# Four normalisations kept in PSUM, queries started on three tiles, and expert sums moved one step, in a two-layer recurrent trunk

## The chip, the cores and the metric

The kernel runs on one core of one Trainium2 chip. The metric is the device time of one launch in microseconds; the median of the runs is compared. The core has five engines: TensorE (PE, with its weight loads shown as PEld), VectorE (DVE), ScalarE (ACT), GpSimd (POOL) and SyncE (SP), which only starts transfers. Each engine works through its own queue in order and waits on semaphores.

## What is computed

Five tiles of 128 tokens (tile 0 is the prompt, tiles 1 to 4 are the sample) with 1024 features pass through two layers. Layer 0 has an mLSTM and retention mixer, layer 1 a Mamba-2 mixer; each is followed by a PEER mixer, which picks 16 of 16384 experts for each of 8 heads. Every one of the four sub-layers ends in the same normalisation, with a gate that is one row of 1024 numbers for the prompt and one for the sample:

```python
x = layer_norm(ALPHA * x + gate * mixer(x * (1 + scale) + shift), ln_g, ln_b)

def block(xb):                                  # PEER, for 128 tokens
    q = (xb @ w_q).reshape(128, 8, 2, 128)
    s = einsum('thcd,hcnd->thcn', q, sub_keys)
    sv, si = top_k(s, 16)                       # per half key
    ...                                         # 16 best of the 256 sums of pairs -> idx, g
    act = gelu(einsum('thkd,td->thk', u_tab[idx], xb))
    return einsum('thk,thkd->td', g * act, v_tab[idx])
```

## The kernel before

The program runs five stages one after the other: modulation and layer 0's mixer, PEER 0, layer 1's mixer, PEER 1, and the output. All five tiles of `x` stay in SBUF. PE is fed by the others through hand-written semaphores: `products` counts finished groups of matmuls, and every consumer has a counter of its own.

**A PEER stage** has four parts on PE. First `modulated` (L408) transposes the five tiles of `x` into PSUM, and ACT and DVE bring them back scaled and split each tile into a high part `hH` (ACT, L1631) and a low part `hL` (DVE, L1142, counted by `hl_ready`). Then come the queries (`peer`, L607): 16 groups, each of two halves of 320 columns (two and a half tiles), each product made of three matmuls of split operands (`split_products`, L590). Weights arrive in four `raw` buffers from SP, ACT rounds them to `wH` (L1610), and POOL makes the remainder `wL` (`low`, L1886, counted by `lo_u`). Third, the activations of all 16384 experts for all tokens (`act_block`) are written to DRAM through `abuf`; the prompt's own go to `prompt_acts`. Fourth come the values: 64 steps `m`, two to each of the 32 half-steps `hs`. In this part ACT makes `wH` (`high`) as soon as PE has finished step m-2, DVE makes `wL` (`low(m)`, L1260), and PE needs both for step m.

**The order of DVE in the value part** is written out (L1280 to L1293): `low(2*hs)`, `weigh(hs+1)` (activations times gates), some experts, `low(2*hs+1)`, `weigh_low(hs+1)`, some experts. The experts are the prompt's: for tile 0 the value rows are not computed for all experts but gathered. POOL fetches 128 activations, one column of `A0` each (`fetch_act`, L1900), and 128 value rows into four buffers `ubuf` (L1909): first 32 activations, then a row and an activation in turn. `add_expert(k)` (L1265) waits at every 32nd expert until 32 activations have landed, multiplies them by their gates, waits for its row, and adds. How many experts are added in a half-step follows from `share` (L1284): the first two are due in half-step 2, the last in half-step 30. When all 128 are added (`acc_done`), ACT loads the two rows of the normalisation into `ubuf[1]` and `ubuf[2]` (L1698, L1699).

**A normalisation** (`layer_norm`, L914 on DVE, L1479 on ACT, L1819 on POOL) goes tile by tile. DVE multiplies the mixer's result in PSUM by the gate row into `f` in SBUF (`gated`), adds `ALPHA * x`, makes the statistics and passes them to ACT for the root. Before it uses the root for the reciprocal `rstd` and the factor `nmr` (L939, L940), DVE multiplies the tile before by `ln_g` (L929, "scale" below) if ACT has normalised it. ACT then applies `rstd` and `nmr` (L1485). POOL adds `ln_b` to tiles 0 to 3 (L1823, "shift" below); for tile 4 DVE does it (L936), and then `x_ready` lets the next stage go on. The multiply into `f` also counts the PSUM banks free (`out_evac`, `oo_evac`, `v_evac`).

Of the kernel before, what the change touches and what calls it, by code (L numbers as in the profile page):

```python
# [10 lines left out]
NT = T // P  # L11
# [3 lines left out]
ALPHA = (2.0 * DEPTH) ** 0.25  # L15
# [50 lines left out]
def trunk(nc, a, o, upto):  # L66
# [237 lines left out]
    ln_stats, ln_factors, ln_normed, x_scaled, x_tile = (sem(n) for n in ("ln_stats", "ln_factors", "ln_normed", "x_scaled", "x_tile"))  # L304

    rows_moved, g_high, act0_gelu = sem("rows_moved"), sem("g_high"), sem("act0_gelu")
    a0_stored = [sem("a0_stored0"), sem("a0_stored1")]
    lo_u, lo_v, idx_ready, v_evac = (sem(n) for n in
        ("lo_u", "lo_v", "idx_ready", "v_evac"))
    gat_full = [sem(f"gat_full{i}") for i in range(NGAT)]  # L310
    a0_full = [sem(f"a0_full{i}") for i in range(4)]
    ab_full, gb_full = [sem("ab_full0"), sem("ab_full1")], [sem("gb_full0"), sem("gb_full1")]
# [43 lines left out]
    with ctx, nc.Block() as block:  # L356
# [3 lines left out]
        def _(pe):  # L360
# [235 lines left out]

            def feature_major_split(slot, m, pair):
                for half in range(2):
                    c = slice(half * HT, (half + 1) * HT)
                    for k in range(KD):  # L600
                        w = slice(k * SLICE + m * P, k * SLICE + (m + 1) * P)
                        last = split_products(PS[:, 2 * pair + half, 0:HT], wH[:, slot, w], wL[:, slot, w], hH[:, k, c], hL[:, k, c],
                                              k == 0, k == KD - 1)
                return last


            def peer(l):  # L607
                modulated(2 * l + 1)
                pe.wait_ge(hl_ready, NT * (l + 1))
                for m in range(2 * H_P):  # L610
                    g = l * 2 * H_P + m
                    if m % 2 == 0:
                        pe.wait_ge(lo_u, l * NU_T + m // 2 + 1)
                    if m >= 2:
                        pe.wait_ge(q_evac, g - 1)
                    done(feature_major_split(m // 2 % NSPLIT, m % 2, m % 2), ("pq", l, m))
                    if m == 0:
                        pe.wait_ge(keys_loaded, 16 * (l + 1))
                    pe.wait_ge(q_evac, g + 1)
                    if m >= 2:  # L620
                        pe.wait_ge(s_used, NT * (g - 1))
                    for t in range(NT):
                        b = 4 + 2 * (m % 2) + (t == NT - 1)
                        last = nc.tensor.matmul(PS[:, b, (t % 4) * P:(t % 4 + 1) * P], qb[:, m % 2, t * P:(t + 1) * P],
                                                keys[:, m, :], start=True, stop=True)
                    done(last, ("ps", l, m))
# [245 lines left out]
        def _(ve):  # L872
# [41 lines left out]
            def layer_norm(n, rows, gated):  # L914

                ve.wait_ge(rows_loaded, 48 * (n + 1))
                settle()
                for i in range(NT + 1):
                    if i < NT:
                        gated(i)  # L920
                        link(V.scalar_tensor_tensor(x[:, i, :], x[:, i, :], ALPHA, f[:, i, :], ALU.mult, ALU.add))
                        for c in range(2):
                            do(V.bn_stats(stat[:, 2 * i + c, :], x[:, i, c * 512:(c + 1) * 512]))
                        settle()
                        V.bn_aggr(mv[:, i, :], stat[:, 2 * i:2 * i + 2, :]).then_inc(ln_stats, 1)
                    t = i - 1
                    if t >= 0:
# [4 lines left out]
                        else:  # L932
# [3 lines left out]
                            V.tensor_tensor(x[:, t, :], x[:, t, :], rows[1], ALU.add).then_inc(x_ready, 1)  # L936
                    if i < NT:
                        ve.wait_ge(dev_ready, 2 + n * NT + i + 1)
                        link(V.reciprocal(rstd[:, i:i + 1], rstd[:, i:i + 1]))  # L939
                        V.scalar_tensor_tensor(nmr[:, i:i + 1], mv[:, i, 0:1], -1.0, rstd[:, i:i + 1], ALU.mult, ALU.mult).then_inc(ln_factors, 1)  # L940
                ve.wait_ge(x_ready, n + 2)

            def even():
# [174 lines left out]
                def gated(t):  # L1118
                    ve.wait_ge(products, at["eo", t])
                    V.tensor_tensor(f[:, t, :].rearrange("p (c d) -> p c d", c=2), PS[:, 2 * (t % 4):2 * (t % 4) + 2, :],  # L1120
                                    rowsB[:, 2 + (t > 0), :].rearrange("p (c d) -> p c d", c=2), ALU.mult).then_inc(out_evac, 1)
                    ve.wait_ge(out_evac, t + 1)

                layer_norm(0, [rowsB[:, 0, :], rowsB[:, 1, :]], gated)

            def peer(l):
# [138 lines left out]
                def add_expert(k):  # L1265
                    if k % 32 == 0:
                        c = slice(k, k + 32)
                        ve.wait_ge(a0_full[k // 32], 16 * 32 * (l + 1))
                        link(V.tensor_tensor(A0[:, c], A0[:, c], g0[:, c], ALU.mult))
# [10 lines left out]
                for hs in range(32):  # L1280
                    low(2 * hs)
                    if hs < 31:
                        weigh(hs + 1)
                    before, share = min(HK, max(0, 9 * (hs - 2) // 2)), min(HK, max(0, 9 * (hs - 1) // 2))  # L1284
                    while added < (share + before) // 2:
# [10 lines left out]
                def gated(t):  # L1296
                    if t == 0:
                        link(V.tensor_tensor(f[:, 0, :], acc0[:], rowsP[2], ALU.mult))
                    else:
                        ve.wait_ge(products, at["vt", l, t - 1])  # L1300
                        V.tensor_tensor(f[:, t, :].rearrange("p (c d) -> p c d", c=2), PS[:, 2 * t - 2:2 * t, :],
                                        rowsP[3].rearrange("p (c d) -> p c d", c=2), ALU.mult).then_inc(v_evac, 1)
                        ve.wait_ge(v_evac, l * 4 + t)

# [3 lines left out]
            def odd():  # L1308
# [107 lines left out]
                def gated(t):  # L1416

                    ve.wait_ge(products, at["oo", t])
                    V.scalar_tensor_tensor(f[:, t, :].rearrange("p (c d) -> p c d", c=2), PS[:, 2 * (t % 4):2 * (t % 4) + 2, :], ssq[:, t:t + 1],
                                           rowsO[:, 2 + (t > 0), :].rearrange("p (c d) -> p c d", c=2), ALU.mult, ALU.mult).then_inc(oo_evac, 1)  # L1420
                    ve.wait_ge(oo_evac, t + 1)

# [13 lines left out]
        def _(act):  # L1436
# [164 lines left out]
            def peer(l):  # L1601
# [46 lines left out]
                for b in range(N_KEYS):  # L1648
# [38 lines left out]
                    if b == N_KEYS - 3:  # L1687
                        weigh_high(0)
                for half in range(2):
                    act.wait_ge(a_stored[half], 16 * 32 * (l + 1))  # L1690
                load_gates(2 * l + 1, gate_rows)
                for hs in range(32):
                    if hs:
                        high(NU_T + 2 * hs)
# [108 lines left out]
        def _(pool):  # L1803
# [76 lines left out]
            def peer(l):  # L1880
# [19 lines left out]
                def fetch_act(k):  # L1900
                    G.indirect_dma_start(A0[:, k:k + 1], None, in_=acts, in_offset=bass.IndirectOffsetOnAxis(ap=idxA[:, k:k + 1], axis=0)  # L1901
                                         ).then_inc(a0_full[k // 32], 16)

# [245 lines left out]
```

## Time and profile before

| | us |
|---|---|
| median of 3 runs | 5341.34 (5338.39 to 5348.19) |
| the profiled execution | 5341.9 |
| its span, first to last instruction | 5340.2 |
| PE busy | 5007.7 (94% of the span) |
| weight loads busy | 4171.0 (78%) |
| DVE busy | 3170.6 (59%) |
| POOL busy | 1499.5 (28%) |
| ACT busy | 1436.8 (27%) |

1.7 us of the profiled execution lie outside its span. A share of busy time is a mean over stages: PE works nearly without a break in the long parts of PEER and stands in the short parts between stages, so what matters is where it stands and for whom. In a row of the timeline the columns are: start in us from the span's start, duration in us, engine, line, operation, output and inputs, count, and in brackets how long the engine had been idle and what ended that. An engine's name with a q (ACTq) is its queue issuing a transfer.

### The profile page before, as it was taken

The page shows a single profiled execution, that of the slowest core. Times are in us where ns is not written, and L with a number is a line of the kernel's source. Part 1 is how long each engine was busy: PE and PEld are TensorE (multiplying, and loading weights), DVE is VectorE, ACT ScalarE, POOL GpSimd, SP SyncE. Part 2 cuts the span into 40 slices and gives each one's busy share as a digit, 9 for nine tenths or more (in the row PEclk, how much of TensorE's full clock was granted, in tenths as well). Part 3 has the DMA queues.
Part 4 walks back from the last instruction along what each step waited for, and adds up shares of the span by engine and source line. Part 5 has one row for each costly group of instructions (what it writes and reads, how often), then busy time and mean ns, then how long its engine had stood idle before and what let it go on. Part 6 is the DMA issues. An engine that isn't in the chain of part 4 may idle for free.

```text
span 5340.2 us, 62753 instructions
## 1 busy us (share of the span) xinstructions
PE 5007.7 (94%) x26071; PEld 4171.0 (78%) x26071; DVE 3170.6 (59%) x5163; ACT 1436.8 (27%) x1788; POOL 1499.5 (28%) x839
## 2 busy tenths in 40 slices
PE   5999779999999989999899999989999999899997
PEld 3767678888888878888666678988888888788886
DVE  2162568927888156666455541379828884366666
ACT  0110022224444222222222222022224443222222
POOL 0020222332232274542011110023332223555531
PEclk8979889999999999999799999999999999999999
DMA  7141012334555578886210011012335554588873
GB/s 300 64 167 63 20 72 76 126 119 146 182 166 177 208 258 299 296 300 242 87 38 33 32 44 48 32 66 101 130 119 169 173 178 162 217 315 296 298 299 139
DMA packets 275268, 835.37 MB, mean 156 GB/s; under 512 B 24434, under 2 KB 157810, under 8 KB 214566
## 3 DMA queue, kind: packets, MB, share of 16 engines
q1 hardware_dynamic: 67104, 520.91, 25.8%
q10 hardware_dynamic: 162824, 176.07, 10.0%
q0 software_dynamic: 45056, 134.38, 7.4%
q8 instruction: 206, 3.38, 0.3%
q14 instruction: 78, 0.64, 0.0%
HBM read 674.40 MB, written 156.80 MB: 156 GB/s over the span
## 4 chain that ended last, share of the span: by engine, by line
PE 88%; DVE 6%; POOL 2%; DMA 1%; ACT 1%; issue 1%; SPq 0%; ACTq 0%; DVEq 0%; POOLq 0%
PE PS L593 20%; PE PS L594 20%; PE PS L595 20%; PE PS L742 3%; PE PS L438 3%; PE PS L855 3%; PE PS L833 3%; PE PS L498 3%; PE PS L662 2%; PE PS L817 2%; POOL A L1901 1%; PE PS L585 1%; DVE EP L1388 1%; DMA ring<-in_w_mod 1%; PE PS L739 1%
## 5 line engine op out<-in xcount | busy, mean ns | idle before, releaser
L1889 POOL TENSOR_TENSOR wL<-raw,wH 128x2048 fp32r<-128x2048 f32 x144 | 668.2, 4641 | 1541.1 <-ACT wH L1610 1541.1
L593 PE MATMUL PS<-hH,wH 128*128 128x512 f32 (+1 forms) x2560 | 964.6, 377 | 29.5 <-DVE hL L1142 28.5
L594 PE MATMUL PS<-hL,wH 128*128 128x512 f32 (+1 forms) x2560 | 960.9, 375 | 0.0
L595 PE MATMUL PS<-hH,wL 128*128 128x512 f32 (+1 forms) x2560 | 959.7, 375 | 0.0
L1610 ACT ACTIVATE wH<-raw 128x2048 fp32r<-128x2048 f32 x272 | 520.6, 1915 | 1055.5 <-PE PS L595 1047.2
L595 PE MATMUL PS<-wH,WL 128*128 128x512 f32 x2048 | 802.1, 392 | 0.0
L593 PEld LDWEIGHTS PS<-hH,wH 128*128 128x128 f32 x2560 | 484.0, 189 | 101.2 <-issue 29.2
L1263 DVE TENSOR_TENSOR wL<-raw,wH 128x2048 fp32r<-128x2048 f32 x128 | 293.3, 2291 | 449.6 <-ACT wH L1610 449.6
L595 PEld LDWEIGHTS PS<-hH,wL 128*128 128x128 f32 x2560 | 483.1, 189 | 82.7
L594 PEld LDWEIGHTS PS<-hL,wH 128*128 128x128 f32 x2560 | 483.9, 189 | 69.6
L1909 POOL DMA_INDIRECT ubuf<-in_v,idxV x256 | 361.6, 1412 | 574.0 <-DVE acc L1275 529.8
L595 PEld LDWEIGHTS PS<-wH,WL 128*128 128x128 f32 x2048 | 385.5, 188 | 86.2
L593 PE MATMUL PS<-wH,wideR 128*128 128x512 f32 x1024 | 405.8, 396 | 30.2 <-DVE wL L1263 29.2
L594 PE MATMUL PS<-wL,wideR 128*128 128x512 f32 x1024 | 404.2, 395 | 0.0
L594 PE MATMUL PS<-wL,WH 128*128 128x512 f32 x1024 | 398.5, 389 | 0.0
L593 PE MATMUL PS<-wH,WH 128*128 128x512 f32 x1024 | 398.3, 389 | 0.0
L1234 DVE TENSOR_TENSOR wide<-wide,PS 128x512 f32<-128x512 f32 x256 | 280.6, 1096 | 173.5 <-ACT wide L1646 173.5
L1275 DVE SCALAR_TENSOR_TENSOR acc<-ubuf,A,acc 128x1024 f32<-128x1024 f32 x254 | 325.6, 1282 | 44.8 <-DMA ubuf<-in_v,idxV 32.0
L1658 ACT ACTIVATE abuf<-PS 128x512 f32<-128x512 f32 x256 | 153.4, 599 | 722.0 <-PE PS L595 722.0
L1901 POOL DMA_INDIRECT A<-prompt_acts,idxA x256 | 293.2, 1145 | 143.6 <-issue 77.4
L1646 ACT ACTIVATE wide<-PS 128x512 f32<-128x512 f32 x256 | 275.1, 1075 | 193.3 <-PE PS L662 188.9
L594 PE MATMUL PS<-wL,hH 128*128 128x256 f32 x1024 | 289.7, 283 | 0.0
(349 smaller groups left out, 8107.8 us busy)
## 6 DMA issues: line engine op xcount, KB each, us to landing
raw<-in_u SPq DMA_DIRECT2D x128, 1024.0 KB, 6.5
raw<-in_v SPq DMA_DIRECT2D x128, 1024.0 KB, 4.9
expert_acts<-abuf ACTq DMA_DIRECT2D x128, 512.0 KB, 3.2
expert_gates<-wide ACTq DMA_DIRECT2D x64, 1024.0 KB, 6.5
wide<-expert_acts SPq DMA_DIRECT2D x64, 1024.0 KB, 5.7
ring<-in_w_mod SPq DMA_DIRECT2D x48, 1024.0 KB, 9.0
wide<-expert_gates SPq DMA_DIRECT2D x16, 2048.0 KB, 11.7
gb<-expert_gates SPq DMA_DIRECT2D x16, 2048.0 KB, 11.8
```

Source lines behind the costliest of these rows:

```text
L438: last = nc.tensor.matmul(PS[:, 2 * pair + half, 0:HT], w[:, k, m * P:(m + 1) * P], hT[:, k, half * HT:(half + 1) * HT], start=(k == 0), s ...
L593: nc.tensor.matmul(out, lhsH, rhsH, start=start, stop=False)
L594: nc.tensor.matmul(out, lhsH, rhsL, start=False, stop=False)
L595: return nc.tensor.matmul(out, lhsL, rhsH, start=False, stop=stop)
L1234: V.tensor_tensor(out, out, gates_[:, 1], ALU.add).then_inc(g_evac, 1)
L1263: V.tensor_tensor(wL[:, n % NSPLIT, :], raw[:, n % NRAW, :], wH[:, n % NSPLIT, :].bitcast(f32), ALU.subtract).then_inc(lo_v, 1)
L1275: V.scalar_tensor_tensor(acc0[:], ubuf[k % NGAT], A0[:, k:k + 1], acc0[:], ALU.mult, ALU.add).then_inc(acc_done, 1)
L1610: S.activation(wH[:, n % NSPLIT, :], raw[:, n % NRAW, :], ACT.Copy).then_inc(hi_ready, 1)
L1646: S.activation(gst[:, s, :, first:first + 4].rearrange("p i t -> p t i"), gates_[:, 0], ACT.Copy).then_inc(g_high, 1)
L1889: G.tensor_tensor(wL[:, n % NSPLIT, :], raw[:, n % NRAW, :], wH[:, n % NSPLIT, :].bitcast(f32), ALU.subtract).then_inc(lo_u, 1)
L1901: G.indirect_dma_start(A0[:, k:k + 1], None, in_=acts, in_offset=bass.IndirectOffsetOnAxis(ap=idxA[:, k:k + 1], axis=0)).then_inc(a0_full[ ...
L1909: G.indirect_dma_start(ubuf[k % NGAT], None, in_=vrows, in_offset=bass.IndirectOffsetOnAxis(ap=idxV[:, k:k + 1], axis=0)).then_inc(gat_ful ...
```

## The change

- **Normalisation.** The gate product is written back into the PSUM banks that it was read from (into `acc0` for tile 0 of PEER), and the addition of `ALPHA * x` reads it there; the banks are counted free by that addition, one instruction later than before. Reciprocal and `nmr` of tile i now stand ahead of the scale of tile i-1.
- **Queries.** The first half of the first query group waits for three tiles of `hL`, the second half for all five; before, the whole group waited for five.
- **Experts.** Activations are counted in groups of 16 on eight semaphores in place of groups of 32 on four. The experts' schedule is one half-step later: the first two are due in half-step 3, and of the last two, one stands before and one behind `low(63)` in half-step 31. The order of POOL's gathers is the same.
- **ACT in the value part.** The wait for the last stored activations and the load of the gate rows (`load_gates`, into `abuf`) move from ahead of the loop to the start of half-step 2.

```diff
-            def feature_major_split(slot, m, pair):
+            def feature_major_split(slot, m, pair, split=None):
                 for half in range(2):
+                    if split is not None:
+                        pe.wait_ge(hl_ready, split + (3 if half == 0 else NT))
...
                 modulated(2 * l + 1)
-                pe.wait_ge(hl_ready, NT * (l + 1))
...
-                    done(feature_major_split(m // 2 % NSPLIT, m % 2, m % 2), ("pq", l, m))
+                    done(feature_major_split(m // 2 % NSPLIT, m % 2, m % 2, NT * l if m == 0 else None), ("pq", l, m))
...
                     if i < NT:
-                        gated(i)
-                        link(V.scalar_tensor_tensor(x[:, i, :], x[:, i, :], ALPHA, f[:, i, :], ALU.mult, ALU.add))
+                        part, evac, count = gated(i)
+                        V.scalar_tensor_tensor(halves(x[:, i, :]), halves(x[:, i, :]), ALPHA, part, ALU.mult, ALU.add).then_inc(evac, 1)
+                        ve.wait_ge(evac, count)
...
                         V.bn_aggr(mv[:, i, :], stat[:, 2 * i:2 * i + 2, :]).then_inc(ln_stats, 1)
+                        ve.wait_ge(dev_ready, 2 + n * NT + i + 1)
+                        link(V.reciprocal(rstd[:, i:i + 1], rstd[:, i:i + 1]))
+                        V.scalar_tensor_tensor(nmr[:, i:i + 1], mv[:, i, 0:1], -1.0, rstd[:, i:i + 1], ALU.mult, ALU.mult).then_inc(ln_factors, 1)
                     t = i - 1
...
-                    if i < NT:
-                        ve.wait_ge(dev_ready, 2 + n * NT + i + 1)
-                        link(V.reciprocal(rstd[:, i:i + 1], rstd[:, i:i + 1]))
-                        V.scalar_tensor_tensor(nmr[:, i:i + 1], mv[:, i, 0:1], -1.0, rstd[:, i:i + 1], ALU.mult, ALU.mult).then_inc(ln_factors, 1)
...
                 def gated(t):
                     ve.wait_ge(products, at["eo", t])
-                    V.tensor_tensor(f[:, t, :].rearrange("p (c d) -> p c d", c=2), PS[:, 2 * (t % 4):2 * (t % 4) + 2, :],
-                                    rowsB[:, 2 + (t > 0), :].rearrange("p (c d) -> p c d", c=2), ALU.mult).then_inc(out_evac, 1)
-                    ve.wait_ge(out_evac, t + 1)
+                    part = PS[:, 2 * (t % 4):2 * (t % 4) + 2, :]
+                    link(V.tensor_tensor(part, part, rowsB[:, 2 + (t > 0), :].rearrange("p (c d) -> p c d", c=2), ALU.mult))
+                    return part, out_evac, t + 1
...
                 def add_expert(k):
-                    if k % 32 == 0:
-                        c = slice(k, k + 32)
-                        ve.wait_ge(a0_full[k // 32], 16 * 32 * (l + 1))
+                    if k % 16 == 0:
+                        c = slice(k, k + 16)
+                        ve.wait_ge(a0_full[k // 16], 16 * 16 * (l + 1))
                         link(V.tensor_tensor(A0[:, c], A0[:, c], g0[:, c], ALU.mult))
...
-                    before, share = min(HK, max(0, 9 * (hs - 2) // 2)), min(HK, max(0, 9 * (hs - 1) // 2))
+                    before, share = min(HK, max(0, 9 * (hs - 3) // 2)), min(HK, max(0, 9 * (hs - 2) // 2))
...
-                for half in range(2):
-                    act.wait_ge(a_stored[half], 16 * 32 * (l + 1))
-                load_gates(2 * l + 1, gate_rows)
                 for hs in range(32):
+                    if hs == 2:
+                        for half in range(2):
+                            act.wait_ge(a_stored[half], 16 * 32 * (l + 1))
+                        load_gates(2 * l + 1, gate_rows)
...
-                                         ).then_inc(a0_full[k // 32], 16)
+                                         ).then_inc(a0_full[k // 16], 16)
```

The `gated` of the two PEER stages and of layer 1's mixer change in the same way.

## Rows read from the trace of the kernel before

**Rows 1.** Waits of PE: line, whom it waited for, total us, times, longest.

```profile
PE PS L593 <- DVE wL L1263: 29.2, 2, 15.1
PE PS L593 <- DVE hL L1142: 28.5, 2, 14.2
PE PS L429 <- POOL x L1823: 23.7, 5, 5.5
```

**Rows 2.** Timeline of DVE in PEER 0's value part, half-step 2.

```profile
1886.78 2.29 DVE L1254 TENSOR_TENSOR wide<-wide,gb 128x2048 f32<-128x2048 f32 x1
...
1913.48 0.75 DVE L1272 TENSOR_SCALAR acc<-ubuf,A 128x1024 f32<-128x1024 f32 x1 [3.26 <-DMA ubuf<-in_v,idxV]
1916.09 1.28 DVE L1275 SCALAR_TENSOR_TENSOR acc<-ubuf,A,acc 128x1024 f32<-128x1024 f32 x1 [1.86 <-DMA ubuf<-in_v,idxV]
1917.30 2.28 DVE L1263 TENSOR_TENSOR wL<-raw,wH 128x2048 fp32r<-128x2048 f32 x1
```

**Rows 3.** Timeline of ACT in the same part: three successive `high` released by PE.

```profile
1893.51 1.92 ACT L1610 ACTIVATE wH<-raw 128x2048 fp32r<-128x2048 f32 x1 [8.97 <-PE PS L595]
...
1904.61 1.91 ACT L1610 ACTIVATE wH<-raw 128x2048 fp32r<-128x2048 f32 x1 [7.38 <-PE PS L595]
1933.86 1.92 ACT L1610 ACTIVATE wH<-raw 128x2048 fp32r<-128x2048 f32 x1 [27.34 <-PE PS L595]
```

**Rows 4.** Timeline of ACT in PEER 1's value part: the same place.

```profile
4649.08 1.91 ACT L1610 ACTIVATE wH<-raw 128x2048 fp32r<-128x2048 f32 x1 [7.38 <-PE PS L595]
4676.12 1.92 ACT L1610 ACTIVATE wH<-raw 128x2048 fp32r<-128x2048 f32 x1 [25.13 <-PE PS L595]
```

**Rows 5.** Timeline of POOL in PEER 0's value part: two activation gathers, the first row gather.

```profile
1874.43 2.36 POOL L1901 DMA_INDIRECT A<-prompt_acts,idxA  x1 [0.30 <-issue]
1877.09 1.90 POOL L1901 DMA_INDIRECT A<-prompt_acts,idxA  x1 [0.30 <-issue]
...
1908.92 0.94 POOL L1909 DMA_INDIRECT ubuf<-in_v,idxV  x1 [0.30 <-issue]
```

**Rows 6.** Transfers issued from 1845 to 1850: count, KB each, us to landing.

```profile
prompt_acts<-abuf ACTq DMA_DIRECT2D x1, 512.0 KB, 11.1
```

**Rows 7.** Timeline of DVE in PEER 0's normalisation.

```profile
2551.43 2.29 DVE L1263 TENSOR_TENSOR wL<-raw,wH 128x2048 fp32r<-128x2048 f32 x1 [8.81 <-ACT wH L1610]
2554.74 1.23 DVE L1298 TENSOR_TENSOR wide<-acc,abuf 128x1024 f32<-128x1024 f32 x1 [1.01 <-DMA ubuf<-in_ln_b]
...
2558.58 0.21 DVE L925 BATCH_NORM_AGGREGATE mv<-stat 128x2 f32<-128x12 f32 x1
...
2559.42 1.22 DVE L1301 TENSOR_TENSOR wide<-PS,abuf 128x1024 f32<-128x1024 f32 x1
...
2563.38 1.17 DVE L929 TENSOR_TENSOR x<-x,ubuf 128x1024 f32<-128x1024 f32 x1
...
2564.66 2.41 DVE L940 SCALAR_TENSOR_TENSOR nmr<-mv,rstd 128x1 f32<-128x1 f32 x1
...
2585.77 0.21 DVE L925 BATCH_NORM_AGGREGATE mv<-stat 128x2 f32<-128x12 f32 x1
...
2593.33 6.47 DVE L908 TENSOR_SCALAR hT<-PS,modT 128x128 f32<-128x128 f32 x20
```

**Rows 8.** Timeline of POOL there: the first shift of the four.

```profile
2564.64 2.41 POOL L1823 TENSOR_TENSOR x<-x,ubuf 128x1024 f32<-128x1024 f32 x1 [49.30 <-DVE x L929]
```

**Rows 9.** Timeline of ACT's queue there: the load of the rows.

```profile
2549.51 0.34 ACTq L1471 DMA_DIRECT2D ubuf<-in_ln_g  x1
```

**Rows 10.** Timeline of POOL at PEER 0's first queries: the second `low`.

```profile
739.82 5.55 POOL L1889 TENSOR_TENSOR wL<-raw,wH 128x2048 fp32r<-128x2048 f32 x1
```

**Rows 11.** Timeline of PE there: the first query matmul.

```profile
741.21 0.60 PE L593 MATMUL PS<-hH,wH 128*128 128x320 f32 x1 [14.23 <-DVE hL L1142]
```

**Rows 12.** Timeline of POOL while DVE sorts out the experts of PEER 0.

```profile
934.08 4.61 POOL L1889 TENSOR_TENSOR wL<-raw,wH 128x2048 fp32r<-128x2048 f32 x1 [9.18 <-ACT wH L1610]
```

**Rows 13.** Timeline of DVE there: a product from PSUM into PSUM.

```profile
934.13 1.23 DVE L1185 TENSOR_TENSOR PS<-PS,sif 128x1024 f32<-128x1024 f32 x1
```

More of the change, by code:

```diff
@@ L304, in trunk @@
     ln_stats, ln_factors, ln_normed, x_scaled, x_tile = (sem(n) for n in ("ln_stats", "ln_factors", "ln_normed", "x_scaled", "x_tile"))
+    t0_added = sem("t0_added")
     rows_moved, g_high, act0_gelu = sem("rows_moved"), sem("g_high"), sem("act0_gelu")
@@ L310, in trunk @@
     gat_full = [sem(f"gat_full{i}") for i in range(NGAT)]
-    a0_full = [sem(f"a0_full{i}") for i in range(4)]
+    a0_full = [sem(f"a0_full{i}") for i in range(8)]
     ab_full, gb_full = [sem("ab_full0"), sem("ab_full1")], [sem("gb_full0"), sem("gb_full1")]
@@ L917, in layer_norm @@
                 settle()
+                halves = lambda z: z.rearrange("p (c d) -> p c d", c=2)
                 for i in range(NT + 1):
                     if i < NT:
-                        gated(i)
-                        link(V.scalar_tensor_tensor(x[:, i, :], x[:, i, :], ALPHA, f[:, i, :], ALU.mult, ALU.add))
+                        part, evac, count = gated(i)
+                        V.scalar_tensor_tensor(halves(x[:, i, :]), halves(x[:, i, :]), ALPHA, part, ALU.mult, ALU.add).then_inc(evac, 1)
+                        ve.wait_ge(evac, count)
                         for c in range(2):
@@ L1297, in gated @@
                     if t == 0:
[L1298 to L1303, printed above, removed]
+                        link(V.tensor_tensor(acc0[:], acc0[:], rowsP[2], ALU.mult))
+                        return acc0[:].rearrange("p (c d) -> p c d", c=2), t0_added, l + 1
+                    ve.wait_ge(products, at["vt", l, t - 1])
+                    part = PS[:, 2 * t - 2:2 * t, :]
+                    link(V.tensor_tensor(part, part, rowsP[3].rearrange("p (c d) -> p c d", c=2), ALU.mult))
+                    return part, v_evac, l * 4 + t
                 layer_norm(2 * l + 1, rowsP, gated)
@@ L1418, in gated @@
                     ve.wait_ge(products, at["oo", t])
-                    V.scalar_tensor_tensor(f[:, t, :].rearrange("p (c d) -> p c d", c=2), PS[:, 2 * (t % 4):2 * (t % 4) + 2, :], ssq[:, t:t + 1],
-                                           rowsO[:, 2 + (t > 0), :].rearrange("p (c d) -> p c d", c=2), ALU.mult, ALU.mult).then_inc(oo_evac, 1)
-                    ve.wait_ge(oo_evac, t + 1)
+                    part = PS[:, 2 * (t % 4):2 * (t % 4) + 2, :]
+                    link(V.scalar_tensor_tensor(part, part, ssq[:, t:t + 1], rowsO[:, 2 + (t > 0), :].rearrange("p (c d) -> p c d", c=2),
+                                                ALU.mult, ALU.mult))
+                    return part, oo_evac, t + 1
                 layer_norm(2, [rowsO[:, 0, :], rowsO[:, 1, :]], gated)
```

## The prediction

> **What bounds the kernel now.** I read the page's busy shares first: PE works 94% of the span, so the time is PE's work plus the places where it stands. The view of PE's waits names those places [rows 1]. Two stands of the value parts (29.2 us, PE waits for `wL` made by DVE), two at the first queries (28.5 us, for `hL`) and five at POOL's shift (23.7 us) are touched by the change. For each I then read the timeline of the engine it waits for.
>
> In the value part DVE ends `weigh(3)` at 1889.1 and then does nothing until the first expert's row is there at 1913.48 [rows 2]: it stands in `add_expert(0)`, behind 32 activation gathers and the first row gather, which POOL issues only at 1908.92 [rows 5]. Behind it in DVE's queue is `low(5)`, which starts at 1917.30 although ACT's half of it was ready at 1893.51 + 1.92 = 1895.4 [rows 2, 3]. PE runs dry. In the normalisation DVE's tiny `nmr` takes 2.41 us because POOL's shift, begun 0.02 us before it, runs for the same 2.41 us [rows 7, 8]: an instruction with two inputs in SBUF waits until POOL's is over.
>
> **The change, part by part.**
>
> *Experts one half-step later.* ACT's `high` is released by PE once a step, normally after 1904.61 - 1893.51 = 11.10 us; over the stall it takes 1933.86 - 1904.61 = 29.25 [rows 3], and 27.04 in PEER 1 [rows 4]. The loss is 18.15 + 15.94 = 34.1 us, of which 29.2 is the stand itself [rows 1] and 4.9 that the step behind it runs slower. Where does the stall go? The first two experts now stand between `weigh(4)` and `low(7)`. PE needs `low(7)` when step 6 is done: 1904.61 + 2 x 11.10 = 1926.8. The row gathers stay behind the same 32 activation gathers, so splitting them into 16s gives little by itself: the row is late last. The second expert ended at 1916.09 + 1.28 = 1917.4. Now DVE doesn't stand but does two more pairs of long instructions ahead of the first row gather. Such a pair stretches two gathers from 0.94 to 2.36 and 1.90 us, so 2.38 a pair [rows 5]: twice 2.38 gives 1922.1, and `low(7)` (2.29, the first of [rows 7]) is done at 1924.4, 2.4 us ahead of need. I count the whole 34.1 as won. The bounds: one or two pairs more use up the 2.4 us and let PE stand up to 3 us a layer; on the other side POOL may begin earlier, since the gate rows (next part) no longer run beside the store of the prompt's activations, whose landing took 11.1 us [rows 6]. The added small products (four a layer) fall where DVE waits for ACT: nothing.
>
> *The end of the value part.* The last expert now stands behind `low(63)`, which starts at 2551.43: 2551.43 + 2.29 + 1.28 = 2555.0. Only then is `acc_done` full and the rows of the normalisation are loaded. Before, that load was issued at 2549.51 [rows 9] and DVE started at 2554.74 [rows 7], 5.23 us later. So the start moves to 2560.2, **5.5 us late**, in both PEERs. PE isn't touched by this; DVE is the bound there.
>
> *Normalisations after PEER.* The profile shows two durations that matter [rows 7]: from `gated` to the end of statistics 3.84 us; from there to the next instruction 0.84 us on tile 0, where root, reciprocal and `nmr` run without POOL. In the new order tile 0 takes 4.68, tiles 1 to 3 take 3.84 + 0.84 + 1.17 (scale) = 5.85 each, and tile 4's statistics come 4.68 + 3 x 5.85 + 3.84 = 26.1 us after the start, where before they came 2585.77 - 2554.74 = 31.0 after it. Then the tail: scale of tile 3 starts 0.84 later, POOL's shift 1.26 after that (2563.38 to 2564.64) and lasts 2.41 [rows 7, 8]; scale of tile 4 has two inputs in SBUF and is caught by it, so it ends at 0.84 + 1.26 + 2.41 + 1.17 = 5.7, and its shift on DVE (1.23) at 6.9; before, 2593.33 - 2585.77 = 7.56. The stage is handed on at 2560.2 + 26.1 + 6.9 = 2593.2 against 2593.33: **0.1 us won**, twice 0.1. The 4.9 + 0.6 us won inside are eaten by the late start. Scale overlaps its neighbour slightly, so up to 0.6 each is possible.
>
> *Normalisations after the mixers.* DVE has long pauses between tiles there, so only the tail counts: 7.56 - 6.9 = 0.65 each, 1.3 for both.
>
> *The product in PSUM.* No row shows the sum of `x` and a PSUM operand at this size. The nearest, a product PSUM with SBUF into PSUM, takes 1.23 us [rows 13], and the form that it replaces 1.22 [rows 7]; I take no difference, with bounds of 0.1 us either way an instruction, which is 1 us a PEER. More important: that product began 0.05 us after POOL's subtraction [rows 12] and ran at its usual time, so an instruction with one operand in SBUF isn't caught by POOL's shift. The banks are counted free one instruction (1.25 us) later; the transposes that wait for it wait for POOL's shift anyway [rows 1], which is later still.
>
> A rule speaks against this edit. The Trainium skill, page "VectorE: DVE Perf Modes", section "The TRN2 errata", gives an instruction reading PSUM 120 fixed cycles where one reading SBUF has 58. By it the new addition would be 0.065 us dearer (an estimate from that table), some 0.8 us over the path of the four normalisations; the product in PSUM above shows no such surcharge.
>
> *Queries on three tiles.* PE's first query starts at 741.21 and had waited 14.2 us, last for `hL` [rows 11]. With three tiles enough, the next thing that is late is POOL's first `low`: its second begins at 739.82 [rows 10], so the first weights are there then. Allowing 0.3 us for the release, PE starts at 740.1: 1.1 us won, 2.2 in both layers, not the 14. The second half's wait is over long before it is reached (24 matmuls later). Bounds: 0 to 1.4 each.
>
> *ACT's wait and gate load.* `high` starts with less delay, but both waits of PE for `wL` are the ones in half-step 2 [rows 1]: it never stood at the start of the part. Nothing won or lost.
>
> **Sum.** 34.1 + 0.2 + 1.3 + 2.2 = 37.8 us. The profiled execution took 5341.9, which gives 5304.1; it lies 0.6 above the median of the runs, so I say 5303.5.
>
> **The rivals.**
>
> *A, the scale of tile 4 gets in first.* POOL and DVE are released within a fraction of a microsecond of one another: POOL by scale of tile 3, DVE by ACT's normalisation. If DVE wins, it doesn't wait out the 2.41 us [rows 8]: at most 9.6 us over four normalisations, 5294. The Trainium skill, "SBUF — State Buffer", section "Who interferes with whom", has it that issue order decides who blocks; the trace agrees for `nmr`, and no run here shows this pair.
>
> *B, part of the stall stays in half-step 3.* The rows come later than 1924.5. Price: a stand of 3 us a layer and as much again for a slower step behind it, 12 us: 5316. For it: only 2.4 us of room. Against it: the lighter store [rows 6].
>
> *C, POOL's shift also catches the PSUM instructions.* Then `gated` of tiles 2 to 4 waits 2.41 us each in both PEERs: 14.5 us, 5318. [Rows 12, 13] speak against it.
>
> *D, the change doesn't remove the stall.* PE waits as long, one half-step on: only 3.7 us are won, 5338. Against it: the gathers have 22 us more.
>
> *E, slower than before: gathers become the bound.* 4.5 experts a half-step of 22.2 us leave 4.9 us for each. A row and an activation take 0.94 + 0.94 plus 0.6 between them, but 4.9 if both were stretched as in [rows 5]. From there on DVE falls behind, and PE with it: half a microsecond more on 96 experts costs 48 us a layer, 5400. Against it: only gathers that meet a long DVE instruction are stretched.
>
> **How the numbers follow.** Forecast 0.63, A 0.13, B 0.13, C 0.04, D 0.04, E 0.03. The range takes in the forecast, A and B with the bounds of the unknown costs: 5291 to 5317, leaving out about one in ten. 0.2% is 10.7 us, about what a measurement of this kernel can tell from no change. Forecast, A, B and C are faster by more: 0.92 with a little taken off; D is the same: 0.05; E slower: 0.03.
>
> **What would show it.** PE's waits should no longer list `wL`; ACT's `high` should come every 11 us through the value part; the first expert should be added about 1918 on the old scale, ahead of `low(7)`. `nmr` should take 0.16 us in every tile and scale of tile 4 some 3 us. The normalisation's first `gated` should start 9 us after `low(63)` begins, not 3.3. The first query should wait for `wL` of POOL. The prediction is wrong if PE stands in half-step 3, if `gated` takes longer than 1.3 us, or if the second expert isn't in by 1924.5.

## The result and the profile after

| | before | after |
|---|---|---|
| median of the launches, us | 5339.86 (5337.68 to 5348.19) | 5310.41 (5303.09 to 5313.83) |
| the profiled execution, us | 5341.9 | 5307.69 |
| its span, us | 5340.2 | 5305.9 |

The ratio of the times is 0.9939, with a 95% interval of 0.9924 to 0.9954: 29 us faster, where the sum of the prediction was 37.8. The time lies 7 us above the predicted 5303.5, inside the range. Launched once more beside other kernels, the changed kernel gave 5308.63 (5302.86 to 5313.84) against 5340.76, again 0.9939 (0.9925 to 0.9952); its stretches, in the table's order below, were 694.30, 9.78 and 8.66, 32.81 and 32.79, 16.73 and 5.82 us.

PE's waits (engine, line, released by: us in total, times, longest) begin so:

```profile
PE PS L396 <- DMA ring<-in_w_mod: 47.9, 6, 25.5
PE PS L430 <- POOL x L1828: 27.4, 6, 5.9
PE PS L594 <- POOL wL L1894: 26.3, 2, 13.1
```

`wL` made by DVE is gone from the list, and at the first queries the releaser is no longer `hL` but POOL's `wL` ([rows 1] has the two that are gone). ACT's `high` in the value part shows the pace, first of PEER 0, then of PEER 1:

```profile
1895.41 1.92 ACT L1614 ACTIVATE wH<-raw 128x2048 fp32r<-128x2048 f32 x1 [8.97 <-PE PS L596]
...
1906.50 1.91 ACT L1614 ACTIVATE wH<-raw 128x2048 fp32r<-128x2048 f32 x1 [7.38 <-PE PS L596]
1917.60 1.92 ACT L1614 ACTIVATE wH<-raw 128x2048 fp32r<-128x2048 f32 x1 [9.19 <-PE PS L596]
...
1928.49 1.92 ACT L1614 ACTIVATE wH<-raw 128x2048 fp32r<-128x2048 f32 x1 [7.17 <-PE PS L596]
...
4640.74 1.92 ACT L1614 ACTIVATE wH<-raw 128x2048 fp32r<-128x2048 f32 x1 [9.18 <-PE PS L596]
...
4651.64 1.92 ACT L1614 ACTIVATE wH<-raw 128x2048 fp32r<-128x2048 f32 x1 [7.17 <-PE PS L596]
```

Behind the part's first pair (12.54 us apart here, 13.02 in the kernel before) no two are more than 11.1 us apart now; [rows 3, 4] had 29.25 and 27.04. DVE there, PEER 0, half-step 3:

```profile
1908.45 2.29 DVE L1266 TENSOR_TENSOR wL<-raw,wH 128x2048 fp32r<-128x2048 f32 x1 [6.60 <-ACT wH L1614]
1910.66 2.28 DVE L1257 TENSOR_TENSOR wide<-wide 128x2048 f32<-128x2048 f32 x1
1912.86 0.17 DVE L1272 TENSOR_TENSOR A<-A,g 128x16 f32<-128x16 f32 x1
1918.63 0.75 DVE L1275 TENSOR_SCALAR acc<-ubuf,A 128x1024 f32<-128x1024 f32 x1 [5.60 <-DMA ubuf<-in_v,idxV]
1921.07 1.28 DVE L1278 SCALAR_TENSOR_TENSOR acc<-ubuf,A,acc 128x1024 f32<-128x1024 f32 x1 [1.69 <-DMA ubuf<-in_v,idxV]
1922.27 2.28 DVE L1266 TENSOR_TENSOR wL<-raw,wH 128x2048 fp32r<-128x2048 f32 x1
```

DVE still stands 5.60 us for the first row, but `low(7)` is done at 1924.55 and PE wants it at 1928.49.

The PEER normalisation, DVE from `low(63)` on, with ACT's queue (ACTq) and POOL's first shift:

```profile
2535.18 2.29 DVE L1266 TENSOR_TENSOR wL<-raw,wH 128x2048 fp32r<-128x2048 f32 x1 [7.61 <-ACT wH L1614]
2537.39 1.28 DVE L1278 SCALAR_TENSOR_TENSOR acc<-ubuf,A,acc 128x1024 f32<-128x1024 f32 x1
2545.17 1.23 DVE L1301 TENSOR_TENSOR acc<-acc,abuf 128x1024 f32<-128x1024 f32 x1 [6.51 <-issue]
```
```profile
2538.70 0.34 ACTq L1475 DMA_DIRECT2D ubuf<-in_ln_g  x1
```
```profile
2555.68 1.23 DVE L1305 TENSOR_TENSOR PS<-PS,abuf 128x1024 f32<-128x1024 f32 x1
2556.93 1.22 DVE L924 SCALAR_TENSOR_TENSOR x<-x,PS 128x1024 f32<-128x1024 f32 x1
...
2571.91 0.16 DVE L932 SCALAR_TENSOR_TENSOR nmr<-mv,rstd 128x1 f32<-128x1 f32 x1
2571.99 1.22 DVE L936 TENSOR_TENSOR x<-x,ubuf 128x1024 f32<-128x1024 f32 x1
2573.38 3.33 DVE L936 TENSOR_TENSOR x<-x,ubuf 128x1024 f32<-128x1024 f32 x1 [0.17 <-ACT x L1489]
2576.74 1.22 DVE L943 TENSOR_TENSOR x<-x,ubuf 128x1024 f32<-128x1024 f32 x1
```
```profile
2555.85 2.35 POOL L1828 TENSOR_TENSOR x<-x,ubuf 128x1024 f32<-128x1024 f32 x1 [34.97 <-DVE x L936]
...
2573.28 2.34 POOL L1828 TENSOR_TENSOR x<-x,ubuf 128x1024 f32<-128x1024 f32 x1 [3.47 <-DVE x L936]
```

Three things are to be read: DVE starts 9.99 us after `low(63)` begins, where [rows 7] had 3.31; `nmr` takes 0.16 in every tile; and beside POOL's shift the product into PSUM and the addition from PSUM keep their 1.23 and 1.22 us, while the scale of tile 4, with two operands in SBUF, takes 3.33 and ends 1.09 us behind the shift's end (2576.71 against 2575.62).

Since single launches of one kernel differ by up to 17 us (the kernel before, in one series, from 5334.19 to 5351.49), small edits are judged by stretches inside the trace that hardly vary. Each number below is the difference of two rows of that kernel's trace (PEER 0 / PEER 1): the value part from ACT's first to its last `high`; from the begin of `low(63)` to the first gate product; from there to the end of `x`; from the end of `x` (the normalisation ahead of a PEER) to PE's first query; and from the last `x` to the end of the span. The medians come from several series, in which the kernel before took 5339.86 to 5341.43.

| kernel | median us | value part | to the product | product to x | x to query | x to end |
|---|---|---|---|---|---|---|
| before | 5339.86 | 712.45 / 710.25 | 3.31 / 3.36 | 38.55 / 38.56 | 17.83 / 17.82 | 4.56 |
| after | 5310.41 | 694.30 / 694.30 | 9.99 / 9.00 | 32.79 / 32.78 | 16.74 / 16.74 | 5.82 |
| sched_only | 5325.69 | 694.30 / 694.30 | 9.83 / 8.74 | 38.48 / 38.50 | 17.81 / 17.81 | 4.55 |
| sixteens_only | 5344.39 | 711.32 / 710.03 | 3.35 / 3.34 | 38.57 / 38.56 | 17.83 / 17.82 | 4.57 |
| half_step_early | 5341.71 | 708.03 / 707.55 | 9.78 / 8.94 | 32.80 / 32.80 | 16.74 / 16.73 | 5.82 |
| experts_after_low5 | 5317.52 | 701.98 / 702.27 | 9.71 / 8.68 | 32.80 / 32.80 | 16.73 / 16.73 | 5.82 |
| query_undone | 5306.31 | 694.30 / 694.30 | 9.76 / 8.69 | 32.81 / 32.79 | 17.81 / 17.84 | 5.82 |
| norms_undone | 5319.62 | 694.30 / 694.30 | 9.79 / 8.68 | 38.48 / 38.51 | 16.72 / 16.73 | 4.58 |
| product_in_f | 5314.62 | 694.30 / 694.30 | 9.81 / 8.70 | 36.13 / 36.12 | 16.74 / 16.74 | 5.82 |
| rows_early | 5293.15 | 694.31 / 694.31 | 2.21 / 2.21 | 32.80 / 32.80 | 16.73 / 16.76 | 5.82 |
| shift3_dve | 5298.45 | 694.30 / 694.30 | 9.78 / 8.61 | 31.70 / 31.70 | 16.73 / 16.74 | 3.56 |
| combined | 5288.06 | 694.31 / 694.31 | 2.21 / 2.21 | 31.70 / 31.69 | 16.73 / 16.72 | 3.54 |
| combined_wf | 5283.26 | 694.30 / 694.30 | 2.21 / 2.21 | 31.68 / 31.69 | 16.75 / 16.75 | 3.57 |

### The profile page after: what moved, and what is told of

Its sections match the earlier page's. It is cut to its first block and busy times, and to the rows that moved or that the text cites. A ratio compares the mean times of both kernels' runs of the same rounds, so it can differ in the third digit from the quotient of the medians.

```text
span 5305.9 us, 62761 instructions
## 1 busy us (share of the span) xinstructions
PE 5003.4 (94%) x26071; PEld 4168.1 (79%) x26071; DVE 3147.5 (59%) x5171; ACT 1436.9 (27%) x1788; POOL 1521.3 (29%) x839
## 5 line engine op out<-in xcount | busy, mean ns | idle before, releaser
L1914 POOL DMA_INDIRECT ubuf<-in_v,idxV x256 | 380.8, 1488 | 562.5 <-DVE acc L1278 517.1
## 6 DMA issues: line engine op xcount, KB each, us to landing
wide<-expert_gates SPq DMA_DIRECT2D x16, 2048.0 KB, 11.6
gb<-expert_gates SPq DMA_DIRECT2D x16, 2048.0 KB, 11.9
```

The costliest lines, as they stand in the source:

```text
L1914: G.indirect_dma_start(ubuf[k % NGAT], None, in_=vrows, in_offset=bass.IndirectOffsetOnAxis(ap=idxV[:, k:k + 1], axis=0)).then_inc(gat_ful ...
```

## The experiments

**The stall: which edit removes it?** From the kernel before, the schedule alone:

```diff
-before, share = min(HK, max(0, 9 * (hs - 2) // 2)), min(HK, max(0, 9 * (hs - 1) // 2))
+before, share = min(HK, max(0, 9 * (hs - 3) // 2)), min(HK, max(0, 9 * (hs - 2) // 2))
```

> The kernel before with the expert schedule alone one half-step later; activations still in 32s, gate load, queries and normalisations as before. Theory (the row gather is late last, a half-step of room is enough): PE's waits no longer list wL made by DVE, ACT's high comes every 11 us through half-steps 2 and 3, 34 us won there; the last expert now stands behind low(63), so each PEER normalisation starts 5.5 to 6.7 us later and, in its old order, wins nothing back: 5339.9 - 34.1 + 11 to 13 = 5317 to 5319. Rival (the grouping in 16s carries the gain, because the product over 32 activations is what DVE stands for): PE still stands over 5 us a layer, 5330 or more. Rival (the moved gate load carries it): the same.

5325.69 us, ratio 0.997 (0.9958 to 0.9981). The value part is 694.30 in both PEERs, with the 32s and the gate load of before, so the schedule alone carries the 34.1 us and neither rival shows. The late start shows too: 47.25 to 48.30 us from `low(63)` to `x` where it was 41.9, 11.8 us lost. By these stretches 22 us are won, and the span is 21 shorter. The time itself is 7 us above the 5317 to 5319 that were expected: beside the 5341.43 of the kernel before in the same series, the medians say 16 us, with an interval of 10 to 22.

The other part alone, 16s in place of 32s in the kernel before:

```diff
-if k % 32 == 0:
-    c = slice(k, k + 32)
-    ve.wait_ge(a0_full[k // 32], 16 * 32 * (l + 1))
+if k % 16 == 0:
+    c = slice(k, k + 16)
+    ve.wait_ge(a0_full[k // 16], 16 * 16 * (l + 1))
```

> The kernel before with activations gathered in 16s alone; schedule as before. Theory: the first expert still starts 8.9 us after the third high of the value part (1913.48 against 1904.61 before), PE stands 14 to 15 us a layer for wL, time within 3 us of before. Rival (the product over 32 activations is what is late): the first expert starts 3 us or more earlier and the stand shrinks by as much, twice.

PE stands as before. DVE makes the product of the first 16 early and then stands 21 us for the row; the waits and DVE's timeline:

```profile
PE PS L593 <- DVE wL L1263: 28.4, 2, 14.8
```
```profile
1896.87 0.17 DVE L1269 TENSOR_TENSOR A<-A,g 128x16 f32<-128x16 f32 x1 [2.90 <-DMA A<-prompt_acts,idxA]
1918.18 0.85 DVE L1272 TENSOR_SCALAR acc<-ubuf,A 128x1024 f32<-128x1024 f32 x1 [21.14 <-DMA ubuf<-in_v,idxV]
```

The value row is what is late; the 16s give nothing by themselves.

**Does PE stand for exactly as long as the row is late?** In the changed kernel the first experts move up again, with two formulas.

```diff
-before, share = ..., min(HK, max(0, 9 * (hs - 2) // 2))
+before, share = ..., min(HK, max(0, 9 * (hs - 2) // 2)) or 2 * (hs == 2)
```

> The changed kernel with its first two experts moved up by half a half-step: they now stand between low(5) and low(6), not between weigh(4) and low(7). Theory (PE stands for exactly as long as the second row is later than PE's need): PE needs low(6) 11.1 us after the high that took 1906.50, at 1917.6; the second expert ends at 1917.4 to 1922.4, so low(6) is done at 1919.7 to 1924.6: a stand of 2 to 7 us a layer, the value part 696 to 703 us instead of 694.3 from its first high to its last, some 5315 to 5328. Rival (the rows come only once DVE has gone through its second pair of long instructions, wherever the experts stand): a stand of over 10 us a layer, as before.

5341.71 us in one launch, a value part of 708 us and, in PE's waits, stands of over 10 us:

```profile
PE PS L594 <- DVE wL L1266: 22.6, 2, 11.9
```

The numbers are those of the rival, but this edit can't tell the two apart, since it puts the experts elsewhere than its expectation says: the loop halves `share`, so expert 0 stands ahead of `low(5)`, as in the kernel before, and only expert 1 behind it. Its longest stand, 11.9 us, is the theory's number for the place where they do stand: with highs at 1902.16 and 1913.26, and `low(5)` begun at 1922.70 and done 2.27 later, it comes 11.7 us after PE's need. The longest waits of the kernel before and of `sixteens_only`, 15.1 and 14.8 us, had a second expert ahead of `low(5)`. What was meant is this:

```diff
-while added < share:
+while added < (2 if hs == 2 else share):
```

> The changed kernel with its first two experts behind low(5) and weigh_low(3), ahead of low(6); the experts that follow stay where they were. Theory (PE stands for as long as the row is later than PE's need): the first expert starts 10 to 12 us after the high that low(6) needs, low(6) is done 16 to 18 us after it, PE needs it 11.1 us after it: a stand of 5 to 7 us in each layer, the value part 700 to 704 us from first to last high instead of 694.3, 5323 to 5333 in all. Rival (any expert ahead of half-step 3 brings back the whole stand): over 11 us a layer, the value part 708 or more.

The first expert starts 9.6 us after the high at 1901.28, a little before the 10 to 12 expected, `low(6)` is done at 1916.78, PE needs it at 1912.38. The single launch took 5317.52 us, under the 5323 to 5333 expected; the value part, 702, is in the expected range. PE's clock there (stretch, its length, PE's busy time with the number of matmuls, granted clock, share of DMA, GB/s):

```profile
PE PS L594 <- DVE wL L1266: 9.6, 2, 5.0
```
```profile
1911.00:1915.00 4.00, 1.28 (x6) 1.00 0.73 224
1915.00:1917.00 2.00, 0.16 (x1) 0.76 0.46 111
1917.00:1921.00 4.00, 4.00 (x10) 0.50 0.89 281
1921.00:1923.00 2.00, 2.00 (x7) 0.53 0.90 344
1923.00:1927.00 4.00, 4.00 (x19) 1.00 0.94 273
```

A stand of 4.6 us in PEER 0 and 5.0 in PEER 1 (5 to 7 were expected) lengthens the value part by 7.7 and 8.0: 3 us more than the stand itself. The granted clock is 0.50 (1.2 GHz) behind it, 10 matmuls in 4 us instead of 19. What the clock takes there is an estimate from these rows: 4.00 x 0.50 + 2.00 x 0.47 = 2.9 us. The longer stands have such a stretch too. In `half_step_early` PE works again at 1925.0, and the clock takes 4.00 x 0.44 = 1.8 us of its 1.8 beside the stand; in the kernel before it works again at 1919.6, and the clock takes 4.4 x 0.50 + 2.00 x 0.42 = 3.0 of 3.1. Two rows of the kernel before, then two of `half_step_early`:

```profile
1922.00:1924.00 2.00, 2.00 (x6) 0.50 0.93 369
1924.00:1926.00 2.00, 2.00 (x7) 0.58 0.83 272
1925.00:1929.00 4.00, 3.98 (x10) 0.56 0.82 284
1929.00:1931.00 2.00, 2.00 (x10) 1.00 0.79 217
```

So the theory holds from a stand of 15 us down to 4.6, and from there to none; the rival of this edit, the whole stand for any expert ahead of half-step 3, fails.

**The queries.** The changed kernel with `pe.wait_ge(hl_ready, NT * (l + 1))` ahead of the first query again.

> The changed kernel with the first query waiting for all five tiles again. Theory: from the end of x (next stage's start on DVE) to the first query 17.8 us instead of 16.7, PE last released by hL, in both layers; 2.2 us lost in all. Rival (POOL's weights set the start either way): 16.7 us, nothing lost.

17.81 and 17.84 us after `x`, released by `hL`, as expected; 1.1 us in each layer. In the time of a launch (5306.31) an edit of 2.2 us can't be seen.

**The normalisations.** The changed kernel with `layer_norm` and the three `gated` of before.

> The changed kernel with the normalisations of before: product back into SBUF, factors behind the scale. Theory: in each PEER normalisation tile 4's statistics come 31.0 us after the first product instead of 26.0, nmr takes 2.4 us beside POOL's shift again, the tail is 7.5 instead of 6.9 us in all four; 5.0 x 2 + 0.7 x 4 = 12.8 us lost, 1.2 of it hidden at the end of the kernel, where the last stores take as long: 5310.4 + 11.6 = 5322. Rival (the late load of the rows, not the order, sets the normalisation's end): under 4 us lost.

5319.62 us, ratio 0.9959 (0.9946 to 0.9972). From product to `x` 38.5 instead of 32.8, 5.7 us in each PEER, the mixers' tails are 0.7 longer each, and the end is 1.2 shorter: 11.6 us by the stretches, as expected, 9 by the medians. `nmr` is caught again:

```profile
2554.60 2.33 DVE L941 SCALAR_TENSOR_TENSOR nmr<-mv,rstd 128x1 f32<-128x1 f32 x1
```

How much of that is the new order, how much the product in PSUM? The changed kernel with the product into `f`:

```diff
-link(V.tensor_tensor(part, part, rowsP[3]..., ALU.mult))
-return part, v_evac, l * 4 + t
+link(V.tensor_tensor(halves_f(t), part, rowsP[3]..., ALU.mult))
+return halves_f(t), v_evac, l * 4 + t
...
```

> The changed kernel with its new order but the gate product written to f in SBUF, as before. Theory (an addition with two operands in SBUF waits out POOL's shift, one with PSUM doesn't): the additions of tiles 2, 3 and 4 end 1.1 to 1.2 us later in each PEER normalisation, from the first product to x 36.3 us instead of 32.8; 7 us lost, 5317. The tails of the mixers' normalisations stay. Rival (the order alone carries the gain): 32.8 us as in the changed kernel.

36.13 us: 2.4 us from the order, 3.3 from PSUM. The addition, now with two operands in SBUF, begins beside POOL's shift and takes 2.34 us in place of 1.22: the shift is over at 2558.29, the addition at 2559.37. So it goes in three tiles:

```profile
2557.03 2.34 DVE L926 SCALAR_TENSOR_TENSOR x<-x,wide 128x1024 f32<-128x1024 f32 x1
```
```profile
2555.95 2.34 POOL L1830 TENSOR_TENSOR x<-x,ubuf 128x1024 f32<-128x1024 f32 x1 [34.78 <-DVE x L938]
```

**The late rows.** In the changed kernel the experts finish a half-step sooner and ACT loads the rows ahead of its last `high`:

```diff
-before, share = min(HK, max(0, 9 * (hs - 3) // 2)), min(HK, max(0, 9 * (hs - 2) // 2))
+before, share = min(HK, max(0, 14 * (hs - 3) // 3)), min(HK, max(0, 14 * (hs - 2) // 3))
...
+if hs == 31:
+    act.wait_ge(acc_done, HK * (l + 1))
+    load_norms(2 * l + 1, rowsP[0], rowsP[1])
 high(NU_T + 2 * hs + 1)
...
-act.wait_ge(acc_done, HK * (l + 1))
-load_norms(2 * l + 1, rowsP[0], rowsP[1])
```

> The changed kernel with a steeper share of experts, 14/3 a half-step for 9/2, so that the last stands in half-step 30, and with ACT's load of the normalisation's rows ahead of the last high. Theory (the rows' landing sets the start): the first product starts 2.2 to 2.6 us after low(63) begins instead of 9.0 and 10.0, x is done 35.3 us after it instead of 41.8 and 42.8; 14 us won, 5296. PE's value part stays at 694.3 us. Rival A (PE's last products are the next thing late): the products of tile 1 or 2 wait for PE, under 8 us won. Rival B (the steeper share overloads DVE or the gathers): PE stands again in the value part, longer than 694.3.

5293.15 us, ratio 0.9916 (0.9899 to 0.9932). The stretches give 14.6 us less than the changed kernel, where 14 were expected; the medians differ by 17. The product follows `low(63)` without a pause, and neither rival shows: the value part is as long, and no product waits for PE.

```profile
2531.53 2.29 DVE L1266 TENSOR_TENSOR wL<-raw,wH 128x2048 fp32r<-128x2048 f32 x1 [8.81 <-ACT wH L1614]
2533.74 1.22 DVE L1301 TENSOR_TENSOR acc<-acc,abuf 128x1024 f32<-128x1024 f32 x1
```

**The tail.** In the changed kernel DVE shifts tile 3 too, between the scales of tiles 3 and 4:

```diff
-if t < NT - 1:
+if t < NT - 2:
     ins.then_inc(x_scaled, 1)
+elif t == NT - 2:
+    link(ins)
+    ve.wait_ge(x_tile, (n + 1) * (NT - 1) - 1)
+    V.tensor_tensor(x[:, t, :], x[:, t, :], rows[1], ALU.add).then_inc(x_tile, 1)
...
-for t in range(NT - 1):
-    pool.wait_ge(x_scaled, n * (NT - 1) + t + 1)
+for t in range(NT - 2):
+    pool.wait_ge(x_scaled, n * (NT - 2) + t + 1)
```

> The changed kernel with the shift of tile 3 done by DVE instead of POOL. Theory: the scale of tile 4 no longer waits 2.1 us for POOL, a shift of 1.22 takes its place: 1.05 us won in the tail of each of the four normalisations, 4.2. At the end of the kernel POOL's closing DRAIN of 10.3 us, which now runs from POOL's last shift to the very end, starts 6 us earlier, and the last store sets the end, some 3 us after x instead of 5.8: another 2.8. In all 7 us, 5303. Rival (the stores are the bound at the end, as in the kernel before, 4.6 us after x): 5.4 us, 5305. Rival (the tail isn't the bound because the next stage waits for something else): under 2 us.

5298.45 us, ratio 0.9929 (0.9912 to 0.9945). Product to `x` is 1.1 us shorter, the mixers' tails are 1.1 shorter too, and the end is 2.3 us nearer to `x`: 6.7 us by the stretches, where 7 were expected; the medians, with runs from 5297.09 to 5309.08, differ by 12. The scale of tile 4 is free again:

```profile
5290.85 1.22 DVE L942 TENSOR_TENSOR x<-x,ubuf 128x1024 f32<-128x1024 f32 x1
5291.99 1.22 DVE L936 TENSOR_TENSOR x<-x,ubuf 128x1024 f32<-128x1024 f32 x1
5293.24 1.23 DVE L947 TENSOR_TENSOR x<-x,ubuf 128x1024 f32<-128x1024 f32 x1
```

**Both, and one step further.** The changed kernel again, the last two edits together, and these with ACT's first two highs moved from ahead of tile 4 to ahead of tile 1 (`if t == NT - 1` becomes `if t == 1`).

> The changed kernel once more, beside the two that follow. Its steps (694.3 us of value part, 16.7 us to the first query, 32.8 us of PEER normalisation, 5.8 us at the end) stay to 0.2 us; the load of the normalisation's rows varies by 1 us, the parts ahead of the first mixer's normalisation by 3 us; 5306 to 5312.

> The changed kernel with both later edits: experts done in half-step 30 with the rows loaded ahead of the last high, and tile 3's shift by DVE. Theory (both lie on the path, one behind the other): x 33.9 us after low(63) begins instead of 41.8 to 42.8, the end 3.6 us after x instead of 5.8, the mixers' tails 1.1 us shorter; 8.4 x 2 + 1.1 x 2 + 2.3 = 21 us under the changed kernel, some 5288. Rival (with the rows early, tile 4's products by PE set the end of the normalisation): less than 16 us under it.

> The combined kernel with ACT's first two highs of a PEER moved from ahead of tile 4 to ahead of tile 1, so that POOL makes the first weights earlier. Theory (POOL's low is the last thing the first query waits for, and DVE's hL have two operands in SBUF as POOL's low has, so each waits for the other): POOL's low starts 7 us earlier, but the three hL fall beside it; the first query 15 to 17 us after x, under 2 us won a layer. Rival (only the weights are late): the query 12 us after x, 10 us won in all, 5278.

`combined` takes 5288.06 us, ratio 0.99 (0.9885 to 0.9915), 21 us less than the changed kernel beside it: the gains add up. `combined_wf` takes 5283.26 us, ratio 0.989 (0.9875 to 0.9905), but its first query comes 16.75 us after `x`, as in all the others, so the move itself won nothing and the difference between the two can't be put down to it. POOL's first `low` starts 4.4 us after `x` instead of 12.0, but DVE's `hL` now runs into it (POOL's two subtractions last from 725.19 to 735.15):

```profile
732.00 4.23 DVE L1149 TENSOR_TENSOR hL<-wide,hH 128x1024 fp32r<-128x1024 f32 x1
```

PE's first query is then released not by POOL's weights but by what DVE does behind that `hL`:

```profile
737.56 0.64 PE L594 MATMUL PS<-hH,wH 128*128 128x320 f32 x1 [13.15 <-DVE wide L1141]
```

## Why the prediction was right, point by point

- *Stall, 34.1 us.* Right to the tenth: 712.45 + 710.25 - 2 x 694.30 = 34.1. The room was larger than forecast. `low(7)` was done at 1924.55 in an execution that reached this place 1.9 us later, so at 1922.65 on the old scale, where 1924.4 stood, and PE came for it 3.9 us later, not 2.4. The two extra pairs cost POOL 4.5 us, near the forecast's 4.76, but its first four gathers took 1.0 us less (one of them 0.94 in place of 2.89), it began 0.25 earlier, and the second row came 0.2 sooner behind the first. Nor is it so that DVE doesn't stand any more: it stood 5.60 us, where no one waited for it. Rivals B, D and E did not happen. B's 3 us for the slower step is what the 4.6 us stand cost (3.1). The wait and gate load of ACT gave nothing, as said: `sched_only`, without that edit, has the same value part.
- *Late start, 5.5 us each.* Right in its mechanism, and `rows_early` shows it; mis-sized in PEER 0. There the first product came 6.47 us after the first row's issue (2538.70 to 2545.17), in PEER 1 5.48, where the prediction took 5.23 from the one load that [rows 7, 9] show. So PEER 0's normalisation lost 0.93 us (42.79 - 41.86) instead of winning 0.1; PEER 1's won 0.13. In every kernel with the late load the product comes about 1 us later after `low(63)` in PEER 0 than in PEER 1. The traces show that it is the second row that lands later, first PEER 0, then PEER 1 of the changed kernel (KB, us to landing):

```profile
ubuf<-in_ln_b ACTq DMA_DIRECT2D x1, 512.0 KB, 6.0
ubuf<-in_ln_b ACTq DMA_DIRECT2D x1, 512.0 KB, 5.0
```

In all nine traces with the late load, one packet of 16 KB of the instruction queue (q8) lies beside PEER 0's load, 2.5 to 2.9 us after the second row's issue and 0.9 to 1.2 us long, and none beside PEER 1's; there the row lands after 5.7 to 6.0 us, here after 4.6 to 5.0. That the packet is the cause was not tried by an edit.
- *Inside the normalisation, 4.9 + 0.6 us.* Measured 38.55 - 32.79 = 5.8. Rival C is refuted: the PSUM instructions ran at 1.22 to 1.23 us beside POOL's shift. The surcharge that the Trainium skill's table of fixed cycles would give ("VectorE: DVE Perf Modes", "The TRN2 errata") doesn't show either: the addition takes 1.22 us with PSUM, and in the kernel before 1.23 with SBUF:

```profile
2560.67 1.23 DVE L921 SCALAR_TENSOR_TENSOR x<-x,wide 128x1024 f32<-128x1024 f32 x1
```

- *Rival A.* It failed by 0.10 us: POOL's shift began at 2573.28, the scale at 2573.38, and it took the 3.33 that the text gave as "some 3". The lead was 0.10 us in all four normalisations, so it is no accident of one execution, but the prediction had no row for it: that the forecast and not A came true was a matter of 0.10 us, of which it knew only that it was small. That the one issued first blocks the other is what the Trainium skill says ("SBUF — State Buffer", "Who interferes with whom"); this pair agrees.
- *Mixers 0.65 each, queries 1.1 each.* The ends of `x` stand 62.43 and 61.74 us behind the first root of the first mixer's normalisation, 121.53 and 120.83 in the second: 0.7 each. Queries 1.08 each, and the next thing that is late is POOL's weights, as said.
- *The sum.* By the stretches 34.1 + 2.2 + 1.4 - 0.8 - 1.3 = 35.6 us against 37.8. Two terms are off. The row load is one: the two PEER normalisations lost 0.8 us where 0.2 was to be won. The other, 1.26, was not in the sum at all: the prediction took the end of the kernel, 4.56 us behind `x`, as fixed, and it became 5.82. The trace's last records show why (start, engine, operation, duration in ns, line):

```
before  5329.42 GpSimd DRAIN 10307           after  5295.39 GpSimd DRAIN 10303
        5335.64 Scalar DMA_DIRECT2D L1798           5300.13 Scalar DMA_DIRECT2D L1803
        5339.74 Scalar COMPARE_BRANCH               5302.83 Scalar COMPARE_BRANCH
        5339.97 GpSimd EVENT_SEMAPHORE              5305.73 GpSimd EVENT_SEMAPHORE
```

POOL ends with a DRAIN (an instruction that closes an engine's program) of 10.3 us that begins with its last shift. Before, it was over at 5339.73, as ACT came through its wait for the last store (5339.74). Now ACT is through that wait at 5302.83 and the DRAIN over at 5305.69, and only then come the closing events of the other engines. Where DVE does the last two shifts (`shift3_dve`), the DRAIN begins with an earlier shift and is over at 5295.35, and the end comes with the stores, at 5297.61, 3.6 us behind `x`.
- *From 35.6 to the measured difference.* The profiled spans differ by 34.2: the unchanged stages ahead of the first normalisation took 3.2 us longer in this execution (the first root at 664.18 instead of 660.95), and others took less. Over all kernels shown, the first `x` was done between 720 and 732 us. What sets that is open; the two traces with 12 us between them, `half_step_early` and `experts_after_low5`, differ by 5.4 us where PE first transposes `x` (104.63 against 99.25), behind the arrival of the first weights, and by 10.2 against 2.6 us in one wait of PE for DVE. The medians' 29 and 32 us lie within that spread, and both intervals (25 to 41 and 26 to 40 us) hold 35.6. So the time came out near the forecast's 37.8 with two small terms wrong in the same direction and a spread between executions that is larger than either.

## What to carry to other kernels

When a step behind a stall is moved, follow what its end releases: the schedule that won 34 us of PE time pushed the last expert behind the last `low` and gave 12 us of it back through a row load. Moving that load was worth 14.6 us by the stretches (2.2 of them the kernel before lost too), more than the 11.5 of the normalisation edit that paid for it. Price a stand of PE like the ones here, 4.6 to 15.1 us, as its length and some 2 to 3 us for the clock behind it. Where POOL works beside DVE, count the operands that each DVE instruction has in SBUF: with one of its two in PSUM it kept its time here, with both in SBUF it waited for POOL. A term that looks fixed at the end of a kernel may be two things that end together.

## What was not expected of the hardware

- POOL's closing DRAIN takes 10.3 us (10,303 to 10,320 ns in all the traces), counted from the start of its last instruction; PE's takes 4.27 us, those of DVE and ACT 12 to 17 ns. A shift that POOL began 10.5 us before the end of the changed kernel set that end; one that it began 13.0 us before the end of `shift3_dve` did not. What the DRAIN waits for isn't shown.
- After a stand of PE of 4.6 us the granted clock was 0.50 to 0.53 for the next 6 us. The extra price is about that of a long stand: 3.1 us on 4.6, 1.8 to 3.1 us on those of 10.8 to 15.1.
